# Expert rows weighted at eviction and added by the scatter to rows that hold the residual

## The edit

The residual rows are stored twice, the second time into a buffer (`summed_rows`) of 1024 rows and 128 spare ones. The router makes a table of each slot's gate, divided by ALPHA, by a second set of products. ScalarE multiplies each expert row by that weight as it leaves PSUM, and the scatter adds to the rows in HBM instead of writing them. Both choices of a token now go to one row, so each scatter waits until the one before it has landed; an empty slot's row goes to a spare row. Combine loads the summed rows straight into `h` and normalises them, with the epsilon divided by ALPHA squared; its multiplication by the gain moves from POOL to VectorE.

```diff
-        y_dram = nc.dram_tensor("expert_rows", (2 * SEQ, D), F32, kind="Internal").ap()
+        y_dram = nc.dram_tensor("summed_rows", (SEQ + P, D), F32, kind="Internal").ap()
...
# output projection, sync
-                    sp.dma_start(m.h_dram[t * P:(t + 1) * P, :], h[:, t, :]).then_inc(stored, 16)
-                sp.wait_ge(stored, 16 * NT)
+                    for rows in (m.h_dram, m.y_dram):
+                        sp.dma_start(rows[t * P:(t + 1) * P, :], h[:, t, :]).then_inc(stored, 16)
+                sp.wait_ge(stored, 32 * NT)
...
# router, tensor
+                for x in range(2):
+                    for t in range(NT):
+                        mm = pe.matmul(ps[:, 4, 0:TABLE], slot[:, x, t, :], share[:, x, t, :],
+                                       start=(x + t == 0), stop=(x == 1 and t == NT - 1))
+                mm.then_inc(tabled, 1)
# router, vector
+                v.tensor_tensor(share[:].rearrange("p x t w -> p (x t) w"), blocks,
+                                wide(m.gates[:].rearrange("p x t -> p (x t)"), TABLE), ALU.mult)
...
+                link(v.tensor_scalar(none, val, 0.0, cst[:, C_TOKEN + NT:C_TOKEN + NT + 1], ALU.is_equal, ALU.mult))
+                link(v.tensor_tensor(none, row, none, ALU.add))
+                link(v.tensor_copy(m.dst_idx[:], none))
...
+                v.wait_ge(tabled, 2)
+                link(v.tensor_scalar(m.weights[:], ps[:, 4, 0:TABLE], 1.0 / ALPHA, None, ALU.mult))
                 link(v.tensor_copy(m.src_idx[:], row))
...
# experts, gpsimd
-                    pool.sem_inc(y_free, 1)
+                    pool.tensor_copy(weight[:, j:j + 1], m.weights[:, bass.ds(b, 1)]).then_inc(y_free, 1)
...
+                    if j:
+                        pool.wait_ge(scattered[0], 16 if before is None else 16 * before + 16)
+                    elif before is not None:
+                        pool.wait_ge(scattered[1], 16 * before)
                     pool.sem_inc(go, 1)
                     pool.indirect_dma_start(m.y_dram, bass.IndirectOffsetOnAxis(ap=idx[:, j, 1:2], axis=0), y[:, j, :], None,
-                                            bounds_check=last_row, oob_is_err=False).then_inc(scattered[j], 16)
+                                            bounds_check=last_row, oob_is_err=True, compute_op=ALU.add).then_inc(scattered[j], 16)
# experts, scalar
-                    act.activation(y[:, j, :], ps[:, 6:8, :].rearrange("p b f -> p (b f)"), ACT.Copy).then_inc(y_out, 1)
+                    act.activation(y[:, j, :], ps[:, 6:8, :].rearrange("p b f -> p (b f)"), ACT.Copy, scale=weight[:, j:j + 1]
+                                   ).then_inc(y_out, 1)
...
# combine, gpsimd and sync
                 for t in range(NT):
-                    norm.gain(pool, t)
                     norm.shift(pool, t)
...
+                    sp.dma_start(h[:, t, :], m.y_dram[t * P:(t + 1) * P, :]).then_inc(s_y[t], 16)
+                    if t == 0:
+                        sp.dma_start(ln[:], a["ln"][layer, 1].partition_broadcast(P)).then_inc(s_ln, 16)
# combine, vector
+                steps.link(v.memset(norm.eps[:], LN_EPS / ALPHA ** 2))
                 for t in range(NT):
-                    x = h[:, t, :]
-                    v.wait_ge(weighted, t + 1)
-                    v.wait_ge(s_y[t % 4], 16 * (t // 4 + 1))
-                    steps.link(v.scalar_tensor_tensor(x, y[:, t % 4, 0, :], m.gates[:, 0, t:t + 1], x, ALU.mult, ALU.add))
-                    v.scalar_tensor_tensor(x, y[:, t % 4, 1, :], m.gates[:, 1, t:t + 1], x, ALU.mult, ALU.add
-                                           ).then_inc(summed, 1)
-                    v.wait_ge(summed, t + 1)
+                    v.wait_ge(s_y[t], 16)
                     norm.statistics(v, steps, t)
                     norm.scale(v, steps, t)
+                    if t == 0:
+                        v.wait_ge(s_ln, 16)
+                    if t:
+                        norm.gain(v, t - 1)
+                norm.gain(v, NT - 1)
# combine, scalar
-                for t in range(NT):
-                    act.activation(h[:, t, :], h[:, t, :], ACT.Copy, scale=ALPHA).then_inc(weighted, 1)
```

More of the change, by code:

```diff
@@ L146, in program @@
         ctl = sb("ctl", [1, TABLE + 1], I32)
-        m = Machine(nc, a, sb, sb_both, sem, ps, h, h_r, hT, hT_r, cst, rows, gates, src_idx, dst_idx, ctl, h_dram, y_dram)
+        weights = sb("weights", [P, TABLE])
+        m = Machine(nc, a, sb, sb_both, sem, ps, h, h_r, hT, hT_r, cst, rows, gates, src_idx, dst_idx, ctl, weights, h_dram, y_dram)
         hybrid(m)
@@ L165, with __init__ @@
 class Machine:
-    def __init__(self, nc, a, sb, sb_both, sem, ps, h, h_r, hT, hT_r, cst, rows, gates, src_idx, dst_idx, ctl, h_dram, y_dram):
+    def __init__(self, nc, a, sb, sb_both, sem, ps, h, h_r, hT, hT_r, cst, rows, gates, src_idx, dst_idx, ctl, weights, h_dram, y_dram):
         self.nc, self.a, self.sb, self.sem = nc, a, sb, sem
@@ L172, in __init__ @@
         self.gates, self.src_idx, self.dst_idx, self.ctl = gates, src_idx, dst_idx, ctl
-        self.h_dram, self.y_dram = h_dram, y_dram
+        self.weights, self.h_dram, self.y_dram = weights, h_dram, y_dram
     def c(self, at, n=P):
@@ L1524, in router @@
         blk = sb(n_("blk"), [P, 2, NT, TABLE], scope=scope)
+        share = sb(n_("share"), [P, 2, NT, TABLE], scope=scope)
         tab = sb(n_("tab"), [P, 3, TABLE], scope=scope)
@@ L1653, in _ @@
                 link(v.tensor_copy(val, ps[:, 3, 0:TABLE]))
+                link(v.tensor_scalar(none, val, float(SEQ), -float(SEQ), ALU.is_gt, ALU.mult))
+                link(v.scalar_tensor_tensor(row, val, -1.0, none, ALU.add, ALU.add))
+                link(v.tensor_scalar(none, val, 0.0, cst[:, C_TOKEN + NT:C_TOKEN + NT + 1], ALU.is_equal, ALU.mult))
+                link(v.tensor_tensor(none, row, none, ALU.add))
+                link(v.tensor_copy(m.dst_idx[:], none))
                 link(v.tensor_scalar(none, val, 0.0, float(NOBODY), ALU.is_equal, ALU.mult))
[L1655 to L1658, removed]
+                link(v.tensor_tensor(row, row, none, ALU.add))
+                v.wait_ge(tabled, 2)
+                link(v.tensor_scalar(m.weights[:], ps[:, 4, 0:TABLE], 1.0 / ALPHA, None, ALU.mult))
                 link(v.tensor_copy(m.src_idx[:], row))
@@ L1677, in expert_blocks @@
         idx = sb(n_("idx"), [P, 2, 2], I32, scope=scope)
+        weight = sb(n_("weight"), [P, 2], scope=scope)
         x, y = hT[:, 0:2, :], hT[:, 2:4, :]
@@ L1753, in _ @@
             def _(pool):
-                last_token, last_row = pool.to_reg(SEQ - 1), pool.to_reg(2 * SEQ - 1)
+                last_token, last_row = pool.to_reg(SEQ - 1), pool.to_reg(SEQ + P - 1)
                 def gather(b, j, before):
@@ L1952, in combine @@
         ln = sb(n_("ln"), [P, 2, D], scope=scope)
-        y = sb(n_("y"), [P, 4, 2, D], scope=scope)
         norm = LayerNorm(m, n_("norm"), scope, ln[:, 0, :], ln[:, 1, :])
         ready = norm.ready
-        s_y = [sem(n_(f"y_in{q}")) for q in range(4)]
-        s_ln, weighted, summed, turned, copied, stored, s_dve = (sem(n_(x)) for x in
-            ("ln_in", "weighted", "summed", "turned", "ht_out", "stored", "dve"))
+        s_y = [sem(n_(f"sum_in{t}")) for t in range(NT)]
+        s_ln, turned, copied, stored, s_dve = (sem(n_(x)) for x in ("ln_in", "turned", "ht_out", "stored", "dve"))
         with nc.Block() as block:
@@ L1968, in _ @@
             def _(sp):
-                sp.dma_start(ln[:], a["ln"][layer, 1].partition_broadcast(P)).then_inc(s_ln, 16)
-                rows = m.y_dram.rearrange("(k t p) d -> t p k d", k=2, p=P)
                 for t in range(NT):
-                    if t >= 4:
-                        sp.wait_ge(summed, t - 3)
-                    sp.dma_start(y[:, t % 4], rows[t]).then_inc(s_y[t % 4], 16)
+                    sp.dma_start(h[:, t, :], m.y_dram[t * P:(t + 1) * P, :]).then_inc(s_y[t], 16)
+                    if t == 0:
+                        sp.dma_start(ln[:], a["ln"][layer, 1].partition_broadcast(P)).then_inc(s_ln, 16)
+                for t in range(NT):
                     if out is not None and t >= 3:
@@ L1986, in _ @@
                 steps = Steps(v, s_dve)
-                steps.link(v.memset(norm.eps[:], LN_EPS))
-                v.wait_ge(s_ln, 16)
+                steps.link(v.memset(norm.eps[:], LN_EPS / ALPHA ** 2))
                 for t in range(NT):
-                    x = h[:, t, :]
-                    v.wait_ge(weighted, t + 1)
-                    v.wait_ge(s_y[t % 4], 16 * (t // 4 + 1))
-                    steps.link(v.scalar_tensor_tensor(x, y[:, t % 4, 0, :], m.gates[:, 0, t:t + 1], x, ALU.mult, ALU.add))
-                    v.scalar_tensor_tensor(x, y[:, t % 4, 1, :], m.gates[:, 1, t:t + 1], x, ALU.mult, ALU.add
-                                           ).then_inc(summed, 1)
-                    v.wait_ge(summed, t + 1)
+                    v.wait_ge(s_y[t], 16)
                     norm.statistics(v, steps, t)
```

(2 more changed lines are left out.)

## The computation

```python
def hierarchical_moe(x, rg_w, rg_b, re_w, re_b, w_gate, w_up, w_down):
    ...                                          # the best of 4 groups, in it the best 2 of 8 experts
    gate = p_top[:, None] * jax.nn.softmax(top_v, axis=-1)
    y = grouped_expert_ffn(xf, expert_idx, gate, w_gate, w_up, w_down)

def grouped_expert_ffn(xf, expert_idx, gate, w_gate, w_up, w_down):
    ...                                          # each expert's tokens in blocks of 128 slots
    def expert_block(args):
        xi, e = args
        hid = jax.nn.silu(xi @ w_gate[e]) * (xi @ w_up[e])
        return hid @ w_down[e]
    ...
    yw = yb.reshape(n_rows, d).astype(F32) * row_w[:, None]
    return jax.ops.segment_sum(yw, row_tok, num_segments=t_len).astype(xf.dtype)

# per layer: DN_ALPHA = 4 ** 0.25, LN_EPS = 1e-5
h = layer_norm(DN_ALPHA * h + mix, ln_g[layer, 0], ln_b[layer, 0])
h = layer_norm(DN_ALPHA * h + ffn, ln_g[layer, 1], ln_b[layer, 1])
```

## Where the time went without the edit

| | |
|---|---|
| median of 3 runs | 2609.52 us (2609.45 to 2613.35) |
| the profiled execution's own time | 2621.36 us |
| its span in the trace | 2619.6 us |
| busy, share of the span | PE 84%, DVE 68%, ACT 52%, POOL 22% |
| DMA over the span | 515.11 MB, mean 197 GB/s |
| experts, 2350 to 2450 us | PE 100.00, DVE 89.49, ACT 80.82, POOL 37.48 us busy; PE clock 1.00; DMA share 1.00, 387 GB/s |
| combine of layer 1, 2580 to 2600 us | PE 0, DVE 18.50, ACT 4.61, POOL 19.77 us busy; DMA share 0.64 |
| last scatter of layer 1 issued, first load of combine issued | 2541.21 us, 2550.72 us |

### Profiler output for the unedited kernel

The page is one execution under the profiler, slowest core; times in us unless marked ns, Lnnn a source line. Parts: engine busy times, 40 slices in busy tenths (PEclk is TensorE's granted clock), DMA queues, the critical chain, the costliest instruction groups (busy, mean ns, idle before and its releaser), DMA issues. The chain is left out here.

```text
span 2619.6 us, 28526 instructions
## 1 busy us (share of the span) xinstructions
PE 2200.8 (84%) x10151; PEld 1793.6 (68%) x10151; DVE 1780.0 (68%) x1558; ACT 1357.4 (52%) x1342; POOL 578.3 (22%) x350
## 2 busy tenths in 40 slices
PE   8999869797957999999992699926939999999960
PEld 5677658686856888888871488405838888888850
DVE  2369665256346998898875651496348899889857
ACT  2235333224116788888873321543117878888852
POOL 0000130000102333333324200110102333333317
PEclk9999965598978999999995799967959999999985
DMA  3011000014107999999973111003119999999945
GB/s 139 25 45 44 12 14 1 24 22 194 42 24 287 385 378 386 388 394 391 388 283 148 65 49 49 1 0 147 41 67 364 388 381 389 386 395 388 388 161 195
DMA packets 130614, 515.11 MB, mean 197 GB/s; under 512 B 37329, under 2 KB 41841, under 8 KB 95985
## 3 DMA queue, kind: packets, MB, share of 16 engines
q1 hardware_dynamic: 111536, 480.57, 48.1%
q0 software_dynamic: 19008, 33.60, 3.4%
HBM read 501.22 MB, written 47.73 MB: 210 GB/s over the span
## 5 line engine op out<-in xcount | busy, mean ns | idle before, releaser
L1907 DVE TENSOR_TENSOR w_lo_e<-raw,w_hi_e 128x2048 fp32r<-128x2048 f32 x192 | 439.3, 2293 | 56.2 <-ACT w_hi_e L1862 50.9
L1862 ACT ACTIVATE w_hi_e<-raw 128x2048 fp32r<-128x2048 f32 x192 | 367.5, 1917 | 96.4 <-PE ps L1310 96.4
L1308 PE MATMUL ps<-w_hi_e,x_hi_e 128*128 128x512 f32 x1024 | 407.2, 398 | 11.1 <-DVE w_lo_e L1907 11.1
L1310 PE MATMUL ps<-w_hi_e,x_lo_e 128*128 128x512 f32 x1024 | 400.8, 391 | 0.0
L1309 PE MATMUL ps<-w_lo_e,x_hi_e 128*128 128x512 f32 x1024 | 400.2, 391 | 0.0
L1907 DVE TENSOR_TENSOR w_lo_e<-raw_more_e,w_hi_e 128x2048 fp32r<-128x2048 f32 x128 | 292.9, 2288 | 65.9 <-ACT w_hi_e L1862 65.9
L1862 ACT ACTIVATE w_hi_e<-raw_more_e 128x2048 fp32r<-128x2048 f32 x128 | 245.7, 1919 | 14.3 <-PE ps L1310 14.3
L1777 POOL DMA_INDIRECT expert_rows<-hT,idx_e x64 | 94.5, 1477 | 683.6 <-ACT hT L1876 683.6
L1308 PEld LDWEIGHTS ps<-w_hi_e,x_hi_e 128*128 128x128 f32 x1024 | 193.5, 189 | 50.9 <-issue 11.9
L1310 PEld LDWEIGHTS ps<-w_hi_e,x_lo_e 128*128 128x128 f32 x1024 | 193.3, 189 | 41.4
L1309 PEld LDWEIGHTS ps<-w_lo_e,x_hi_e 128*128 128x128 f32 x1024 | 193.6, 189 | 38.4
(11 more groups left out here) (382 smaller groups left out, 4456.2 us busy)
## 6 DMA issues: line engine op xcount, KB each, us to landing
raw<-in_moe_w_up SPq DMA_DIRECT2D x126, 1024.0 KB, 7.6
raw_more_e<-in_moe_w_down SPq DMA_DIRECT2D x64, 1024.0 KB, 7.7
raw_more_e<-in_moe_w_gate SPq DMA_DIRECT2D x62, 1024.0 KB, 7.1
hT<-in_moe_w_gate SPq DMA_DIRECT2D x62, 1024.0 KB, 7.0
raw<-in_moe_w_down SPq DMA_DIRECT2D x62, 1024.0 KB, 8.8
y_c<-expert_rows SPq DMA_DIRECT2D x16, 1024.0 KB, 7.1
w_ch<-in_w_ch SPq DMA_DIRECT2D x17, 512.0 KB, 3.6
w_out_o<-in_w_out SPq DMA_DIRECT2D x8, 1024.0 KB, 8.0
```

Of the source, the lines that this page charges most:

```text
L1308: pe.matmul(out, lhs[0], rhs[0], start=start, stop=False)
L1310: return pe.matmul(out, lhs[1], rhs[0], start=False, stop=stop)
L1862: act.activation(w_hi[:, p.split, :], ring[p.raw], ACT.Copy).then_inc(taken, 1)
L1907: v.tensor_tensor(w_lo[:, p.split, :], ring[p.raw], w_hi[:, p.split, :].bitcast(F32), ALU.subtract).then_inc(split, 1)
```

## Expected

In the expert stage the prediction took DMA to follow PE, which is busy without a gap. Combine -54, router +14, second store and last scatter +8, experts +15 gave -17 us: 2592 us, range 2568 to 2655 us.

## Measured

The kernel now needs 2.0% more time.

The changed kernel takes 2662.55 us (2661.89 to 2668.97), the kernel before 2611.43 us beside it on the same chip: a ratio of 1.0201, 95% interval 1.0182 to 1.0220. It is slower by 2%, about 8 us above the upper end of the stated range, 2655 us.

The account below looks back on a forecast made before the run.

Parts of the forecast that it names:

- The ring absorbs most of that; I allow 15 us: Expert stage: the ring of weight slots absorbs most of the scatter's growth, leaving a cost of 15 us over both layers.
- the scatter to grow by 1.4 to 2.1 us a block: Expert stage: software DMA takes 1.4 us a block, half of it scatter; the scatter may grow by 1.4 to 2.1 us.
- The rates that I named, 347 to 423 GB/s: Expert stage: transfers already run at 347 to 423 GB/s, given as part of the doubt about the estimate.
- Half the slots of a block are empty and are skipped today; now all 128 rows are written: Expert stage scatter: empty slots' rows now travel too, and each destination is read first; part of the 1.4 to 2.1 us growth.
- eight tiles of the combine stage save 23 us and its start and end 4 more, 54 us for both layers: Combine: a tile falls from 6.77 to 3.9 us; smaller first load and shorter end perhaps 4 us; 54 us saved.
- About 7 us a layer: Router: a second set of sixteen equal products ahead of the first gather costs about 7 us a layer, 14 in all.
- 8 us: Second store of each residual tile and a slower last scatter: may cost 8 us.
- each scatter's wait for the one before fits in a block: Expert stage: the chaining of scatters should fit in a block of about 17.5 us.
- The prediction's way to the other side, 2667 us: Expert stage: DMA has no reserve, every block grows 1.4 us, 64 blocks add 90 us, about 2667 us; slower: 0.34.

Follow-up runs that it names:

- the first move: Changed kernel with empty slots skipped, addition kept, and rank r's slot moved to partition 8 * (r mod 16) + r div 16: 2634.44 us, ratio 1.0070.
- the second: Changed kernel with empty slots skipped, addition kept, and slots dealt by rank's low four bits to 16 groups (64 a + 4 b + 0..3 and 32 more): 2605.26 us, ratio 0.9949.

## Afterwards

### Why the prediction was wrong

**The outcome's main cause.** The scatter's addition doubles the DMA time of a row: a 4 KB packet takes 327 ns with it and 159 ns without. A weight load lands in 16 parts and is done only with the last, which in the changed kernel came 9.7 us behind the first, and before 1.9 us. So the fullest of the 16 DMA engines counts, and those that serve most of the valid rows (the slots that hold a token, which fill a block from the front) had almost no time left. The expert stages grew by 61.5 us over both layers; that is more than the whole loss, 51 us. With the addition alone left out of the scatter the kernel took 2603.6 us (ratio 0.9949) and the stages had their old length. With the addition kept and the empty slots skipped, it took 2660.0 us with the valid rows at the front of a block and 2605.3 us (ratio 0.9949) with them dealt evenly to the engines: only where the rows stand differs, and there the addition is harmless. By the traces the parts of the change add up to 50 us: experts +61.5, router +13.2, last scatters +6.0, combine -30.7.

**"The ring absorbs most of that; I allow 15 us" is the step that failed.** The prediction took the loads to follow PE, and the ring of six weight slots to cover a longer scatter: 15 us for both layers, where 61.5 us came. The size of the work was right: I expected the scatter to grow by 1.4 to 2.1 us a block as a mean of the engines, and the packets give 2.6 - 0.6 = 2.0 us (eight added rows an engine at 327 ns, against four plain ones at 159 on average). The reserve was wrong. The rates that I named, 347 to 423 GB/s, are totals of 16 engines and say nothing of the fullest. By the medians of the packets, an estimate, an engine with eight valid rows had, in the kernel before, 32 packets of 8 KB (309 ns) and 32 of 4 KB (159 ns) for a block's weights, 15.0 us, then eight gathered and eight scattered rows of 159 ns, 1.3 us each: 17.5 us, against 17.67 us that PE takes for a block. The reserve was about 1%. With additions the sum is 15.0 + 1.3 + 2.6 = 18.9 us; the trace shows 19.2 us between scatters in the slow part of the stage. With the empty slots skipped and the valid rows dealt evenly it is 15.0 + 0.65 + 1.3 = 17 us, and PE sets 17.67 us again. Dealing the rows evenly without skipping the empty slots was not run; the same sum gives 15.0 + 0.65 + 2.6 = 18.3 us on every engine, more than PE takes.

The Trainium skill, page DMA: Bandwidth & Descriptors, section The descriptor swizzle, says which engine serves a partition in a transfer of 128 partitions: the first 64 belong to eight engines, four partitions at a time, and each comes round again 32 partitions on. The runs agree. Sixteen sets of eight neighbouring partitions gave back only half (2634 us), with eight of a load's 16 parts still late; the sets of that section of the Trainium skill gave back all (2605 us). Counted over those sets, the valid rows of the 64 blocks (18 to 125 a block, by the traces' packets) put 7.6 rows a block on the fullest engine as they stood, 7.1 after the first move and 4.5 after the second: an estimate, which has the order of the three times but leaves open why the first move gave back as much as half.

That an added row takes 327 ns against 159 is measured; that it is read first and written afterwards is not visible in the trace. The Trainium skill, page DMA: Bandwidth & Descriptors, section Rules for kernel authors, says that an accumulating DMA reads its destination and writes it later, which fits the doubling.

**"Half the slots of a block are empty and are skipped today; now all 128 rows are written" was priced as part of the growth and costs nothing that shows.** Skipping them again, with the addition kept, saved nothing beyond noise (2660.0 us, ratio 1.0180 against 1.0201), and writing them without addition cost nothing (2603.6 us against 2603.1 us with them skipped). By the sums above most empty rows travel on the engines that have time: with eight rows to add and none to gather, 15.0 + 2.6 = 17.6 us, just under PE.

**That eight tiles of the combine stage save 23 us and its start and end 4 more, 54 us for both layers, held in one layer.** Layer 1's stage became 26.9 us shorter, a tile fell from 6.77 to 3.56 us. Layer 0's became 3.8 us shorter, at 7.20 us a tile. There, and only there, ScalarE also copies the transposed tiles to SBUF. In its order the copy of the tile before stands ahead of the next square root, and that copy waits for the multiplication, the addition and the transposes, of which the multiplication now stands behind the next tile's statistics on VectorE. I had counted VectorE and POOL and left ScalarE's order out. With the copy put one tile later, the tile took 3.57 to 3.64 us and the kernel 19 us less, by the ratios (1.0129 against 1.0201).

**"About 7 us a layer" for the router and "8 us" for the second store and slower last scatter were right**: +6.6 us a layer, and 6 us for the wait behind both last scatters, with no loss from the second store in the output projection. **That each scatter's wait for the one before fits in a block was right**: each of the 64 scatters was released by ScalarE's eviction, none by the scatter before, which landed after 11.1 us at the median, in blocks of 19 us.

The prediction was 2592 us, a gain of 17 us. The rest of the change does gain, about 0.5%, and the addition turns that into a loss of 2%. The prediction's way to the other side, 2667 us, named the case that came, DMA without reserve. That its time lies only 4 us off is partly luck: it put 90 us on the expert stages, since every block was to grow by 1.4 us, and 61.5 us came. Blocks did grow by 1.5 us, though not all: the first few of a layer still ran at PE's pace, and so did the last, whose loads end. Against that it counted 54 us of gain in the combine stages, and 30.7 us came.

### What to carry to other kernels

A transfer ends with its slowest engine. Where an indirect DMA moves only part of its rows, count the rows of the fullest DMA engine, not the mean, and compare that sum with the stage's other limit; a total rate below the peak is no reserve. If valid rows fill a tile from the front, skip the empty slots and deal the valid ones over the partitions by engine. Here, where a slot is found by comparison with a constant, that made the router 1.5 us a layer longer (53.2 us against 51.7 from the last shift to the first gather) and the expert stages 57 us shorter in all (1187.3 us against 1244.3 with the empty slots skipped alone).

When an engine's order interleaves the end of one tile with the start of the next, moving work to another engine lengthens the loop that runs through all of them: follow one tile's chain round before summing busy times.

### What the runs showed of the hardware that was not expected

- At the median an added row of 4 KB took 327 ns of its DMA engine, a plain one 159 ns, an added row of 2 KB 176 ns; a skipped slot's packet 9 ns.
- 403 GB/s on average over 300 us cost PE nothing, while 360 GB/s with additions of the valid rows alone, which filled some engines more than others, held it up (PE busy for 288.78 us of 300). The engines' busy share read 1.01 and 1.00.
- In the slow stage POOL's gather instruction took 2.8 us at the median against 1.04 us before, though its work was the same; it cost nothing that could be seen, and why is left open.
